# A depthwise convolution's taps shared out anew: fewer on TensorE and VectorE, eleven sums per channel block on GpSimd

**Profile.** The page is one execution under the profiler, slowest core; times in us unless marked ns, Lnnn a source line. Parts: engine busy times, 40 slices in busy tenths (PEclk is TensorE's granted clock), DMA queues, the critical chain, the costliest instruction groups (busy, mean ns, idle before and its releaser), DMA issues.

```text
span 2221.1 us, 39216 instructions
## 1 busy us (share of the span) xinstructions
PE 2161.8 (97%) x16249; PEld 2074.1 (93%) x16249; DVE 1017.2 (46%) x1303; ACT 671.1 (30%) x1024; POOL 136.0 (6%) x133
## 2 busy tenths in 40 slices
PE   8999999899979999999999999999999899999997
PEld 8999999877769999999999999999987799999997
DVE  4444433288956444433254443233455464444322
ACT  5222222343333322222232222222332242222222
POOL 0000001100003000002100000121000030000000
PEclk9999999999989999999999999999999999999999
DMA  4322223311103322322233322332224133332321
GB/s 141 92 85 85 83 88 88 97 58 39 58 5 90 101 85 85 89 84 86 83 95 90 90 85 81 88 97 77 67 58 136 64 95 95 89 90 85 95 79 67
DMA packets 338763, 185.65 MB, mean 84 GB/s; under 512 B 6013, under 2 KB 334943, under 8 KB 338669
## 3 DMA queue, kind: packets, MB, share of 16 engines
q1 hardware_dynamic: 335228, 172.78, 26.6%
q0 software_dynamic: 3200, 11.64, 1.6%
q10 hardware_dynamic: 256, 0.10, 0.0%
HBM read 177.29 MB, written 8.05 MB: 83 GB/s over the span
## 4 chain that ended last, share of the span: by engine, by line
PE 92%; DVE 3%; issue 2%; ACT 2%; DMA 1%; POOL 0%; ACTq 0%; SPq 0%; DVEq 0%
PE ps L421 80%; PE ps L886 4%; PE ps L442 4%; ACT w_hi L401 1%; PE ps L893 1%; PE ps L1069 1%; PE ps L1075 0%; DMA hist_in<-in_state_conv 0%; DMA pin<-in_gla_onorm_g 0%; PE ps L1008 0%; PE ps L1016 0%; DVE x L1461 0%; DVE x L1667 0%; PE ps L982 0%; DVE ta L1649 0%
## 5 line engine op out<-in xcount | busy, mean ns | idle before, releaser
L421 PE MATMUL ps<-xg_hi,w_hi 128*128 128x272 f32 x3344 | 697.3, 290 | 3.6 <-DVE tb L1409 1.6
L421 PE MATMUL ps<-xg_hi,w_lo 128*128 128x272 f32 x3344 | 693.4, 289 | 0.0
L421 PE MATMUL ps<-xg_lo,w_hi 128*128 128x272 f32 x3344 | 691.1, 288 | 0.0
L401 ACT ACTIVATE w_hi<-raw 128x1024 fp32r<-128x1024 f32 x329 | 348.3, 1059 | 1024.5 <-PE ps L421 974.3
L408 DVE TENSOR_TENSOR w_lo<-raw,w_hi 128x1024 fp32r<-128x1024 f32 x329 | 414.7, 1263 | 443.5 <-ACT w_hi L401 443.0
L421 PEld LDWEIGHTS ps<-xg_hi,w_hi 128*128 128x128 f32 x3344 | 528.2, 189 | 7.0 <-issue 2.5
L421 PEld LDWEIGHTS ps<-xg_lo,w_hi 128*128 128x128 f32 x3344 | 527.2, 189 | 0.0
L421 PEld LDWEIGHTS ps<-xg_hi,w_lo 128*128 128x128 f32 x3344 | 523.5, 189 | 0.0
L421 PE MATMUL ps<-h_hi,w_hi 128*128 128x272 f32 x1536 | 318.3, 288 | 1.6 <-DVE x L1461 0.9
L421 PE MATMUL ps<-h_hi,w_lo 128*128 128x272 f32 x1536 | 317.9, 288 | 0.0
L421 PE MATMUL ps<-h_lo,w_hi 128*128 128x272 f32 x1536 | 316.6, 288 | 0.0
(11 more groups left out here) (258 smaller groups left out, 1296.0 us busy)
## 6 DMA issues: line engine op xcount, KB each, us to landing
raw<-in_ffn_w_gate SPq DMA_DIRECT2D x88, 512.0 KB, 3.8
raw<-in_ffn_w_up SPq DMA_DIRECT2D x88, 512.0 KB, 3.8
raw<-in_ffn_w_down SPq DMA_DIRECT2D x64, 512.0 KB, 4.0
raw<-in_gla_w_in SPq DMA_DIRECT2D x25, 512.0 KB, 3.8
raw<-in_ffn_w_down SPq DMA_DIRECT2D x32, 384.0 KB, 3.4
raw<-in_conv_w_pw SPq DMA_DIRECT2D x24, 512.0 KB, 4.2
raw<-in_gla_w_out SPq DMA_DIRECT2D x8, 512.0 KB, 4.0
st<-in_state_gla POOLq DMA_DIRECT2D x4, 1024.0 KB, 9.4
```

Source lines behind the costliest of these rows:

```text
L401: nc.scalar.activation(w_hi[:, n % RING], raw[:, n % RAW], ACT.Copy).then_inc(w_high, 1)
L421: last = nc.tensor.matmul(ps[:, 2 * pair + c, 0:HALF], w[:, r, k, :], a[:, k0 + k, c * HALF:(c + 1) * HALF], start=(k0 + k == 0 and w is w ...
```

**Starting point.**

| | before |
|---|---|
| median of 3 runs | 2223.0 us (2222.79 to 2224.39) |
| the profiled execution's own time | 2222.79 us |
| span of its trace | 2221.1 us |
| mean granted TensorE clock | 0.987 of full |
| TensorE busy | 2161.8 us (97%) |
| VectorE busy | 1017.2 us (46%) |
| ScalarE busy | 671.1 us (30%) |
| GpSimd busy | 136.0 us (6%) |
| TensorE diagonal taps (L886), all | 88.9 us busy, 204 matmuls of 592 ns |

**Reference program.**

```python
D_MODEL = 1024
SEQ = 512
CONV_WIDTH = 31

def conv_module(h, state, w_pw1, b_pw1, w_dw, b_dw, ln_g, ln_b, w_pw2, b_pw2):
    u = h @ w_pw1 + b_pw1
    a, gate = jnp.split(u, 2, axis=-1)
    u = a * jax.nn.sigmoid(gate)
    full = jnp.concatenate([state.astype(u.dtype), u], axis=1)
    c = lax.conv_general_dilated(full, w_dw[:, None, :].astype(u.dtype), window_strides=(1,),
                                 padding='VALID', dimension_numbers=('NWC', 'WIO', 'NWC'),
                                 feature_group_count=D_MODEL) + b_dw
    c = jax.nn.silu(layer_norm(c, ln_g, ln_b))
    y = c @ w_pw2 + b_pw2
    new_state = full[:, -(CONV_WIDTH - 1):]
    return y, new_state
```

**Modification.** TensorE's taps per block become 5 and 6 in turn, then 11 and 16. For 12 further taps of each block (5 in the last) ScalarE writes the product of the shifted u with the tap: the first straight into a running sum (pool_sum, two buffers), the others into a ring of six buffers (tap_prod), from which GpSimd adds them to the running sum, one tensor_tensor of 128x512 each, every add waiting for the one ahead of it. VectorE keeps 13 or 12 taps per block, then 7 and 9; its steps of a block now begin when all of GpSimd's adds of that block are done, since it goes on with the same running sum. ScalarE writes the tail copies and tap 0 after the sixth product (in the last block after the fifth), and the next block's diagonals after the last one.

```diff
--- before.py
+++ after.py
@@ -140,15 +140,18 @@
         tail_out = at("tail_out", [P, D], F32, B0 + M * BLK + 8192)
 
 
-        PE_TAPS = [12] * (M - 2) + [14, 16]
-        ACT_TAPS = 1
-        DVE_TAPS = [TAPS - 1 - ACT_TAPS - a for a in PE_TAPS]
+        PE_TAPS = [5, 6] * (M // 2 - 1) + [11, 16]
+        POOL_TAPS = [12] * (M - 1) + [5]
+        DVE_TAPS = [TAPS - 1 - a - b for a, b in zip(PE_TAPS, POOL_TAPS)]
         tap_base = [sum(d + 2 for d in DVE_TAPS[:m]) for m in range(M + 1)]
         PSUM_STEP = [min(d // 2 * 2, 6) for d in DVE_TAPS]
+        pool_base = [sum(POOL_TAPS[:m]) for m in range(M + 1)]
+        PRODS = 6
         POOL_SQ = (1, 3, 5)
         PE_SQ = tuple(m for m in range(M) if m not in POOL_SQ)
         diag = at("diag", [P, 2, max(PE_TAPS), P], F32, HHI)
-        odd_sum = at("odd_sum", [P, 2, SEQ], F32, HLO)
+        tap_prod = at("tap_prod", [P, PRODS, SEQ], F32, HLO)
+        pool_sum = at("pool_sum", [P, 2, SEQ], F32, HLO + PRODS * SEQ * 4)
 
         rs = at("rs", [P, M, T], F32, HHI)
         G = P // CH
@@ -238,6 +241,7 @@
         c_tap0 = sem("c_tap0")
         c_diag = sem("c_diag")
         c_prod = sem("c_prod")
+        c_padd = sem("c_padd")
         c_pe = sem("c_pe")
         c_tap = sem("c_tap")
         c_samp = sem("c_samp")
@@ -769,6 +773,14 @@
                                state_conv[0, b * NB // 2:(b + 1) * NB // 2, :, :].rearrange("b t d -> (b t) d")
                                ).then_inc(c_hist, 16)
             nc.gpsimd.memset(uext[:, :, 0:HIST], 0.0).then_inc(c_zero, 1)
+            for m in range(M):
+                for j in range(1, POOL_TAPS[m]):
+                    k = pool_base[m] - m + j - 1
+                    pool.wait_ge(c_prod, pool_base[m] + j + 1)
+                    if j > 1:
+                        pool.wait_ge(c_padd, k)
+                    nc.gpsimd.tensor_tensor(pool_sum[:, m % 2, :], pool_sum[:, m % 2, :], tap_prod[:, k % PRODS, :],
+                                            ALU.add).then_inc(c_padd, 1)
 
             for i, term in enumerate((sqt, ns)):
                 pool.wait_ge(c_sq, POOL_SQ[i + 1] + 1)
@@ -1196,16 +1208,23 @@
                 high(act, pw1.s0 + 2 * m + 1 + AHEAD)
                 act.wait_ge(c_u, m + 1)
                 wait(act, c_tap, tap_base[m - 1] if m >= 2 else 0)
-                i = 1 + PE_TAPS[m]
-                nc.scalar.activation(odd_sum[:, m % 2, :], uext[:, m, i:i + SEQ], ACT.Copy, scale=tap(i, m)).then_inc(
-                    c_prod, 1)
-                nc.scalar.activation(cv[:, m, 0:SEQ], uext[:, m, 0:SEQ], ACT.Identity,
-                                     bias=par[:, C_BDW + m:C_BDW + m + 1], scale=tap(0, m)).then_inc(c_tap0, 1)
-                nc.scalar.activation(tail[:, m, 0:HIST], uext[:, m, SEQ:SEQ + HIST], ACT.Copy)
-                nc.scalar.activation(
-                    tail[:, m, HIST:].rearrange("p (b t) -> p b t", t=DEC),
-                    uext[:, m, HIST + SEQ:].rearrange("p (b t) -> p b t", t=SEG)[:, :, HIST:], ACT.Copy
-                ).then_inc(c_tail, 1)
+                for j in range(POOL_TAPS[m]):
+
+                    k = pool_base[m] - m + j - 1
+                    if j:
+                        wait(act, c_padd, k - PRODS + 1)
+                    i = 1 + PE_TAPS[m] + j
+                    nc.scalar.activation(tap_prod[:, k % PRODS, :] if j else pool_sum[:, m % 2, :],
+                                         uext[:, m, i:i + SEQ], ACT.Copy, scale=tap(i, m)).then_inc(c_prod, 1)
+                    if j == min(POOL_TAPS[m], PRODS) - 1:
+
+                        nc.scalar.activation(tail[:, m, 0:HIST], uext[:, m, SEQ:SEQ + HIST], ACT.Copy)
+                        nc.scalar.activation(
+                            tail[:, m, HIST:].rearrange("p (b t) -> p b t", t=DEC),
+                            uext[:, m, HIST + SEQ:].rearrange("p (b t) -> p b t", t=SEG)[:, :, HIST:], ACT.Copy
+                        ).then_inc(c_tail, 1)
+                        nc.scalar.activation(cv[:, m, 0:SEQ], uext[:, m, 0:SEQ], ACT.Identity,
+                                             bias=par[:, C_BDW + m:C_BDW + m + 1], scale=tap(0, m)).then_inc(c_tap0, 1)
                 if m + 1 < M:
                     diagonals(m + 1)
             act.preload_act_table_set(LN_EXP)
@@ -1382,12 +1401,12 @@
             def conv_block(m):
 
 
-                j = 1 + PE_TAPS[m] + ACT_TAPS
-                total, odd = cv[:, m, 0:SEQ], odd_sum[:, m % 2, :]
+                j = 1 + PE_TAPS[m] + POOL_TAPS[m]
+                total, pooled = cv[:, m, 0:SEQ], pool_sum[:, m % 2, :]
                 dve.wait_ge(c_tap0, m + 1)
-                dve.wait_ge(c_prod, m + 1)
+                dve.wait_ge(c_padd, pool_base[m + 1] - m - 1)
                 for step in range(DVE_TAPS[m] + 2):
-                    part = odd if step % 2 and step != PSUM_STEP[m] else total
+                    part = pooled if step % 2 and step != PSUM_STEP[m] else total
                     if step:
 
                         wait(dve, c_tap, tap_base[m] + step - (0 if step == DVE_TAPS[m] + 1 else 1))
@@ -1395,7 +1414,7 @@
                         dve.wait_ge(c_pe, m + 1)
                         last = nc.vector.tensor_tensor(total, total, ps[:, 4 + m % 2, :], ALU.add)
                     elif step == DVE_TAPS[m] + 1:
-                        last = nc.vector.tensor_tensor(total, total, odd, ALU.add)
+                        last = nc.vector.tensor_tensor(total, total, pooled, ALU.add)
                     else:
                         last = nc.vector.scalar_tensor_tensor(out=part, in0=uext[:, m, j:j + SEQ], scalar=tap(j, m),
                                                               in1=part, op0=ALU.mult, op1=ALU.add)
```

**Effect.**

| | before | after |
|---|---|---|
| median | 2223.03 us (2222.79 to 2224.39) | 2247.15 us (2246.98 to 2248.29) |
| span of the trace | 2221.1 us | 2247.4 us |
| TensorE busy | 2161.8 us | 2145.6 us |
| VectorE busy | 1017.2 us | 1055.8 us |
| ScalarE busy | 671.1 us | 709.5 us |

What follows compares the result with a forecast made beforehand. GpSimd was to bound the depthwise stage at 25.8 us a block, moving the last tap from 628 to near 637 us; with 2 to 4 us for TensorE's slower restart, about +12 us gave 2235 us, range 2216 to 2262.

Steps and rivals of the forecast that it cites:

- With the new shares TensorE and VectorE both need less than the 23.25 us a block of the kernel before: Depthwise stage, per channel block: TensorE falls from 23.25 to some 17.7 us, VectorE from some 20.7 to about 18.
- A GpSimd add and a VectorE operation with two SBUF inputs don't run side by side at full speed: Depthwise stage: a 544-column GpSimd add takes 1.34 us with VectorE idle, 1.92 beside one 0.79 us two-input operation.
- GpSimd pays for the overlap and sets the pace at 25.8 us a block: Depthwise stage: GpSimd's 11 adds take 14.8 us alone plus 11.0 of overlap; TensorE and VectorE wait for it.
- The row that misled: Profile row of the kernel before: a GpSimd add took 1.92 us beside VectorE, read as GpSimd losing about 0.57 us.
- The sum of the stage: Depthwise stage from 444 us: 20, 155, 10 and 7.5 us put the last tap near 637 us, where it was 628.
- TensorE idle for longer ahead of the layer norm's moments and restarting at a lower clock, 2 to 4 us: After the depthwise stage: TensorE idles longer before its moments and restarts at a lower clock, 2 to 4 us more.
- The rival on the faster side: Depthwise stage: an add stays near 1.84 us, a block takes 20.3, the kernel 2203 us; faster given 0.14.
- The forecast's price per column of VectorE's operations: Depthwise stage: GpSimd loses 1.05 ns per two-input VectorE column; about 10,500 columns per block make 11.0 us.

**Why the direction was right and the size wrong.**

**The cause.** The changed kernel took 2247.15 us for 2223.03 because GpSimd's adds keep VectorE waiting. VectorE's operations with two inputs in SBUF and GpSimd's adds take turns by whole instructions. Beside the adds a 512-column tap step comes every 1.67 us in place of 0.66. Per channel block VectorE loses about 9.6 us (27.6 us from one block's gating to the next, for 18.0 with the adds cut to 8 columns), passes what TensorE needed before (23.25 us) and becomes the chain. With the adds cut to 8 columns and every wait kept, the kernel took 2182.95 us. With as many wide adds on unrelated data put into the kernel before, where no other engine waits for them by a semaphore, it rose from 2222.86 to 2277.9 us. Together they show that the loss is neither the handshakes nor the taps' new shares.

**With the new shares TensorE and VectorE both need less than the 23.25 us a block of the kernel before, when GpSimd leaves them alone: right.** With the adds cut to 8 columns a block took 17.2 to 18.1 us by TensorE's chain, for 17.7 forecast, and VectorE's blocks came every 18.0 us, for 18 forecast. ScalarE, held to be no limit at about 14 us a block, was busy for 13.1 of 27.4 us in the changed kernel.

**A GpSimd add and a VectorE operation with two SBUF inputs don't run side by side at full speed: right.** It had been read from two adds of 544 columns in the kernel before, 1.34 us with VectorE idle and 1.92 beside a VectorE operation.

**GpSimd pays for the overlap and sets the pace at 25.8 us a block: wrong, the step that failed.** The forecast charged 11.0 us of waiting per block to GpSimd and none to VectorE. Measured, GpSimd's eleven adds took 19.5 us, 4.7 over the 14.8 that they were reckoned to take alone, and then it stood idle for about 8 us. (Part of the 4.7 is no waiting: an add with no two-input VectorE operation beside it took 1.29 us, and the next started 1.44 us after it, where 1.34 had been reckoned.) VectorE lost 9.6 us and was busy for 27.07 of 27.40 us. The row that misled was one-sided: there VectorE's operation had started at 405.45 us and the add at 405.55, so that GpSimd came second and waited the other's stream out. In the changed kernel both engines have work queued; each then waits for the other's instruction, and the one with the shorter instructions waits the longer share. A pair takes 1.67 us. Alone GpSimd needs 1.44 for its add and so loses 0.2; VectorE needs 0.66 for its step and loses 1.0.

The Trainium skill, "SBUF — State Buffer", section "Who interferes with whom", calls the pair of ports that the two engines share an exclusive lock, taken for a whole instruction by whichever issues first, and says that "Issue order, not op shape, decides who blocks." The traces agree: GpSimd was the one held up in the kernel before (1.92 us for 1.34), VectorE at each tap step in the changed one (1.67 us for 0.66). The same section has a VectorE instruction with at most one SBUF input, outside the modes that use both ports, not contend. The step that adds TensorE's sum from PSUM agrees: 0.68 us in the midst of the adds, as in the kernel before. One operation with a single tensor input was held up, though: with as many wide adds put into the kernel before, a tensor_scalar of 32 columns took 1.32 us in place of 0.24. Whether it ran in one of those modes no run here shows.

**The sum of the stage: too small.** The forecast put the last tap at 637 us, 9 us later than before. VectorE's last add of block 7 ended at 651.9, for 626.5 in the kernel before, 25.4 us later. (The forecast had put the latter at 628, where the means are, so that its own starting point was 1.5 us late.) GpSimd was near its forecast: it finished block 0 after 19 us, for 20, and block 6 at 624.0 us, for 619. But VectorE was behind it by then. It ended block 5's steps at 627.2, had block 7's gating, samples and low halves ahead of it, and began block 6's steps at 636.6 us, 12.6 us after GpSimd had finished that block. The forecast had let VectorE wait for GpSimd and never lag behind it.

**TensorE idle for longer ahead of the layer norm's moments and restarting at a lower clock, 2 to 4 us: not seen at that size.** From the last tap step to the second pointwise product it took 18.1 us after and 19.3 before; the product's first stretch then took 27.14 us for 26.05. The granted clock was low there in both kernels: 0.70 from 652 to 670 us after, 0.73 from 630 to 645 us before. TensorE's mean granted clock fell to 0.86 between 445 and 655 us (0.99 before), a mean over both of its levels, as it stood idle between its slots. But TensorE wasn't the chain there, and that cost nothing that these runs show.

**The rival on the faster side, an add that stays near 1.84 us and so a stage 20 us shorter: its premise held and its end didn't.** An add took 1.77 us on average, less than that. But it looked at GpSimd alone, and the loss was VectorE's.

**What to carry to other kernels.**

Work moved from VectorE to GpSimd isn't free where VectorE's operations then running have two inputs in SBUF. Against these each 512-column add cost VectorE 0.9 to 1.0 us, more than the 0.66 us that a multiply-add of a whole tap costs on VectorE itself. One input alone doesn't make an operation safe: beside the adds a tensor_reduce took its 1.19 us as before, and a tensor_scalar of 32 columns 1.32 us for 0.24. When two engines share a path, work out the loss of both, and read from the timeline which one had come first in the row that you scale up. Here the new shares were worth 40 us with adds of 8 columns, which leave nearly all of the summing out, and lost 24 with the full ones.

**What the runs showed of the hardware that I had not expected.**

With both engines' queues full, VectorE and GpSimd alternate one for one. Either engine can be the one that is held up: a tap step that started 0.33 us behind an add waited (501.83 and 501.50 us), while a low half that started within 0.01 us of one took 1.22 us as alone, and the add took 2.37 in place of 1.29. The pitch of a 512-column VectorE step follows the length of GpSimd's instruction: 0.66 us alone, 1.02 beside 512-column copies, 1.13 beside 256-column adds, 1.67 beside 512-column adds. From 256 to 512 columns that is 2.1 ns more per column of the add. A turn is less than the two pitches added (1.44 + 0.66): in the changed kernel a step ended 0.55 us after the add ahead of it (505.31 and 504.76 us), and that add 1.15 us after the step ahead of it (503.61 us), so that only part of each instruction's time has to wait for the other.

The wait doesn't go by VectorE's own length. A two-input operation of 32 columns that met an add took 1.25 us for 0.25, a tap step of 512 columns comes after 1.67 for 0.66, and a low half of 1024 columns took 2.32 us for 1.22: about 1 us more each time. The forecast's price per column of VectorE's operations was the wrong measure; what counts is how many of them meet an add, and how long the add is.

```profile
459.72 1.25 DVE L1437 SCALAR_TENSOR_TENSOR uext<-ta,par,tb 128x32 f32<-128x32 f32 x1
```
